# Squares of the latent rows: from ScalarE to VectorE in a decoder layer

**Profile.** The page is one execution under the profiler, slowest core; times in us unless marked ns, Lnnn a source line. Parts: engine busy times, 40 slices in busy tenths (PEclk is TensorE's granted clock), DMA queues, the critical chain, the costliest instruction groups (busy, mean ns, idle before and its releaser), DMA issues.

```text
span 3262.6 us, 50913 instructions; the slowest of 8 cores (3240.5 to 3262.6 us)
## 1 busy us (share of the span) xinstructions
PE 2892.6 (89%) x16873; PEld 1389.5 (43%) x17136; DVE 1153.4 (35%) x2072; ACT 1768.4 (54%) x2653; POOL 473.9 (15%) x422
## 2 busy tenths in 40 slices
PE   4789888888898878876689999999899999999997
PEld 1333233233233323221124444444466666666665
DVE  2553434224325343411212333333433434343332
ACT  2358798899766779878883232323323333232322
POOL 1101010010010101010002343434410101010101
PEclk9899999999998999977799999999999999999999
DMA  8634254151343915044012232223610101010010
GB/s 160 113 67 89 58 93 66 43 75 30 78 72 85 116 46 78 14 77 72 1 46 84 67 109 85 84 84 130 224 68 27 53 27 53 27 44 35 27 40 27
DMA packets 102279, 226.11 MB, mean 69 GB/s; under 512 B 6800, under 2 KB 42768, under 8 KB 99984
## 3 DMA queue, kind: packets, MB, share of 16 engines
q0 software_dynamic: 49952, 91.73, 17.4%
q1 hardware_dynamic: 52080, 131.11, 11.9%
HBM read 243.23 MB, written 71.30 MB: 96 GB/s over the span
## 4 chain that ended last, share of the span: by engine, by line
PE 73%; ACT 12%; issue 8%; DVE 4%; DMA 3%; POOL 0%; ACTq 0%; POOLq 0%; DVEq 0%; SPq 0%; another core or an unknown queue 0%
PE ps L1394 14%; PE ps L1426 13%; PE ps L1115 10%; PE ps L354 5%; PE ps L1119 5%; PE ps L1103 3%; ACT t_aT L656 3%; PE ps L517 3%; PE ps L513 3%; ACT t_ef L676 3%; PE ps L453 2%; PE ps L497 2%; PE ps L464 2%; PE ps L487 2%; ACT t_scr L668 2%
## 5 line engine op out<-in xcount | busy, mean ns | idle before, releaser
L1394 PE MATMUL ps<-t_h2T,t_wup 128*128 128x256 bf16 x4096 | 523.0, 273 | 0.5 <-ACT t_rl L1447 0.5
L1447 ACT ACTIVATE t_rl<-ps 128x256 bf16<-128x256 f32 x512 | 194.3, 383 | 590.9 <-PE ps L1394 575.2
L1426 PE MATMUL ps<-t_wdn,t_uT 128*128 128x512 bf16 x1936 | 498.6, 379 | 5.9
L1394 PEld LDWEIGHTS ps<-t_h2T,t_wup 128*128 128x128 bf16 x4096 | 399.5, 98 | 138.8 <-issue 0.7
L1510 DVE TENSOR_TENSOR t_uT<-t_rl 128x256 bf16<-128x256 bf16 x512 | 213.4, 424 | 570.6 <-ACT t_rl L1447 538.9
L1115 PE MATMUL ps<-t_hTc,t_wg 128*128 128x512 bf16 x1503 | 359.6, 379 | 1.9 <-issue 0.3
L1150 ACT ACTIVATE t_gt<-ps,t_cols 128x512 f32<-128x512 f32 x192 | 131.7, 687 | 406.5 <-PE ps L1115 406.4
L676 ACT ACTIVATE t_ef<-ps 128x1024 f32<-128x1024 f32 (+2 forms) x320 | 285.8, 893 | 121.2 <-PE ps L457 106.3
L658 ACT ACTIVATE t_aT<-ps 128x1024 bf16<-128x1024 f32 (+1 forms) x352 | 311.0, 903 | 70.9 <-PE ps L471 31.0
L656 ACT ACTIVATE t_aT<-ps 128x1024 bf16<-128x1024 f32 (+2 forms) x320 | 286.6, 896 | 87.3 <-PE ps L517 84.0
L354 PE MATMUL ps<-t_hT,t_wch 128*128 128x512 bf16 (+1 forms) x1180 | 293.0, 383 | 42.5 <-DMA t_wch<-w 20.6
(11 more groups left out here) (135 smaller groups left out, 3182.4 us busy)
## 6 DMA issues: line engine op xcount, KB each, us to landing
t_wch<-w POOLq DMA_DIRECT2D x144, 256.0 KB, 4.7
t_rx<-x SPq DMA_DIRECT2D x32, 512.0 KB, 6.5
out<-t_rx SPq DMA_DIRECT2D x32, 512.0 KB, 3.3
t_x<-out SPq DMA_DIRECT2D x16, 1024.0 KB, 5.1
out<-t_x SPq DMA_DIRECT2D x16, 1024.0 KB, 4.0
t_og<-oscr SPq DMA_DIRECT2D x8, 1536.0 KB, 10.5
t_xs<-x SPq DMA_DIRECT2D x16, 512.0 KB, 6.0
t_ef<-x SPq DMA_DIRECT2D x16, 512.0 KB, 5.5
```

The lines of the kernel that those rows point to most:

```text
L1394: m = e.matmul(ps[:, slot, 0:UT], wup[f // 4][:, k, (f % 4) * 128:(f % 4 + 1) * 128], h2T[n % 2][:, k, :], start=k == 0, stop=k == 7)
L1426: m = e.matmul(ps[:, 4 + z, :], uT[j % NU_T][:, tb * 128:(tb + 1) * 128], wdn[f // 4][:, f % 4, half * 512:(half + 1) * 512], start=f == 0 ...
L1447: e.activation(out=rl[i % 3][:], in_=ps[:, slot, 0:UT], func=AF.Relu).then_inc(ub.free[slot], 1)
```

**Old kernel.**

| | before |
|---|---|
| median of three runs | 3258.24 us |
| the profiled execution's own time | 3264.13 us |
| its span on the slowest core | 3262.6 us |
| TensorE matmul busy (PE) | 2892.6 us, 89% |
| ScalarE busy (ACT) | 1768.4 us, 54% |
| VectorE busy (DVE) | 1153.4 us, 35% |
| chain that ended last, share of the span | PE 73%, ACT 12%, DVE 4%, DMA 3% |

**Computes.**

```python
h = rms_norm(x, ln_mix_pre[l])
proj = jnp.einsum('bsd,de->bse', h, w_in[l])
c_q, c_kv, k_r, sb_qkv, q_m, gate_logits = jnp.split(proj, IN_SPLITS, axis=-1)
c_q = rms_norm(c_q, q_norm[l])      # 384 wide: chunks 0 to 2
...
c_kv = rms_norm(c_kv, kv_norm[l])   # 256 wide: chunks 3 and 4
```

**Patch.** VectorE now squares chunks 0 to 4 itself: after the copy to `cqkv` it waits for its own copy (a new semaphore, `s_ce`) and multiplies the bank by the copy into `sq`, and only then frees the bank. ScalarE's `square` and its place in the weave are gone. A latent chunk has one release instead of two and is no longer on the list `by_act`; the sums of squares still are. The buffers of the phase also move to other addresses in SBUF, and six small buffers of a later phase with them.

```diff
-    wch = [at("wch%d" % i, [128, 8, 128], BF16, 2.25 + 2 * i) for i in range(NW)]
-    w1v = at("w1v", [128, 8, 512], BF16, 10.25)
...
+    wch = [at("wch%d" % i, [128, 8, 128], BF16, 8.25 + 9 * i) for i in range(NW)]
+    sq = at("sq", [128, 3, TG], BF16, 14.25)
...
+    w1v = at("w1v", [128, 8, 512], BF16, 37.25)
+    cqkv = at("cqkv", [128, 5, TG], BF16, 45.25)
...
-                yield from chunk(("pj", n, j), TG, 2 if j < 5 else 1)
+                yield from chunk(("pj", n, j), TG)
...
-        def square(n, a, j):
-            slot, _, value = pj.at[("pj", n, j)]
-            e.wait_ge(pj.free[slot], value - 1)
-            if j == 0:
-                e.wait_ge(s_rope, 8 * (n + 1))
-            if j == 3:
-                e.wait_ge(pj.full, pj.at[("sumq", n)][1])
-            e.activation(out=sq[:, a, :], in_=ps[:, 6 + slot, :], func=AF.Square).then_inc(pj.free[slot], 1)
...
-            for j in (0, 1, 2):
-                yield ("fill", pj.at[("pj", n, j)][1])
-                square(n, j, j)
...
-            for j in (3, 4):
-                yield ("fill", pj.at[("pj", n, j)][1])
-                square(n, j - 3, j)
...
                 if j < 5:
-                    i = e.tensor_copy(out=cqkv[:, j, :], in_=z)
+                    e.tensor_copy(out=cqkv[:, j, :], in_=z).then_inc(s_ce, 1)
+                    if j == 3:
+                        e.wait_ge(pj.full, pj.at[("sumq", n)][1])
+                    e.wait_ge(s_ce, 5 * n + j + 1)
+                    i = e.tensor_tensor(out=sq[:, j % 3, :], in0=z, in1=cqkv[:, j, :], op=ALU.mult)
```

More of the change, by code:

```diff
@@ L192, in phase_a @@
     rstd = at("rstd", [128, 4], F32, 2.0625)
-    wch = [at("wch%d" % i, [128, 8, 128], BF16, 2.25 + 2 * i) for i in range(NW)]
-    w1v = at("w1v", [128, 8, 512], BF16, 10.25)
[L195 to L226, removed]
+    wuq = at("wuq", [128, 3, 1024], BF16, 2.25)
+    wch = [at("wch%d" % i, [128, 8, 128], BF16, 8.25 + 9 * i) for i in range(NW)]
@@ new lines, in phase_a @@
+    sq = at("sq", [128, 3, TG], BF16, 14.25)
+    wuk = at("wuk", [128, 2, 512], BF16, 23.5)
+    cs = at("cs", [128, TG], F32, 32.25)
+    w1v = at("w1v", [128, 8, 512], BF16, 37.25)
+    cqkv = at("cqkv", [128, 5, TG], BF16, 45.25)
+    xs01 = [at("xs%d" % i, [128, 1024], F32, a) for i, a in enumerate((28.25, 50.25))]
+    hT = at("hT", [128, 8, TG], BF16, 74.25)
+    wuv = at("wuv", [128, 2, 512], BF16, 86.25)
+    rq = at("rq", [128, TG], F32, 88.25)
+    rkv = at("rkv", [128, TG], F32, 90.25)
@@ new lines, in phase_a @@
+    SBK, SBV = {3: 54.25}, {3: 58.25}
+    LK, LV, LR = {3: 10.25}, {3: 19.25}, {3: 34.25}
+    for i, ks in enumerate((0, 1, 2, 4)):
+        SBK[ks], SBV[ks] = 92.25 + 8 * i, 96.25 + 8 * i
+        LK[ks], LV[ks], LR[ks] = 124.25 + 9.125 * i, 128.25 + 9.125 * i, 132.375 + 9.125 * i
+    sbk = [at("sbk%d" % i, [128, 4, TG], BF16, SBK[i]) for i in range(NSLOT)]
+    sbv = [at("sbv%d" % i, [128, 4, 512], BF16, SBV[i]) for i in range(NSLOT)]
+    kn = [at("kn%d" % i, [128, 4, TG], BF16, LK[i]) for i in range(NSLOT)]
@@ new lines, in phase_a @@
+    vm = [at("vm%d" % i, [128, 4, 512], BF16, LV[i]) for i in range(NSLOT)]
+    kr = [at("kr%d" % i, [128, TG], BF16, LR[i]) for i in range(NSLOT)]
+    sbq, qn, qr, qm = ([at("%s%d" % (name, i), [128, 4, TG], BF16, a) for i, a in enumerate(places)] for name, places in (
+        ("sbq", (62.25, 160.75)), ("qn", (66.25, 164.75)), ("qr", (70.25, 168.75)), ("qm", (82.25, 172.75))))
+    memK = at("memK", [128, 4, 256], BF16, 176.75)
+    memV = at("memV", [128, 2, 512], BF16, 178.75)
+    ef = [at("ef%d" % i, [128, 2, TG], F32, 180.75 + 4 * i) for i in range(2)]
@@ L227, in phase_a @@
+    scr = at("scr", [128, 4, 1024], BF16, 188.75)
+    aT = [at("aT%d" % i, [128, 2, TG], BF16, 196.75 + 2 * i) for i in range(3)]
+    nrm = at("nrm", [128, TG], F32, 202.75)
+    oc = at("oc", [128, TG], F32, 204.75)
+    yk = at("yk", [128, TG], BF16, 206.75)
     cq, ckv = cqkv[:, 0:3, :], cqkv[:, 3:5, :]
@@ L243, in phase_a @@
     s_w1v, s_pos = sem(nc, c["sems"], "s_w1v"), sem(nc, c["sems"], "s_pos")
-    s_hst = sem(nc, c["sems"], "s_hst")
+    s_hst, s_ce = sem(nc, c["sems"], "s_hst"), sem(nc, c["sems"], "s_ce")
     s_ost = {k: [sem(nc, c["sems"], "s_ost_%s%d" % (k, i)) for i in range(2)] for k in ("sb", "mem", "mla")}
@@ L1340, in phase_d @@
     junk = at("junkd", [128, 1024], BF16, 192.25)
-    ss, lnv, rstd, ssz, lnz, rsz = (at(name, [128, 2], F32, 206.5 + i / 32) for i, name in enumerate(
-        ("ssd", "lnvd", "rstdd", "ssz", "lnz", "rsz")))
+    ss, lnv, rstd, ssz, lnz, rsz = (at(name, [128, 2], F32, a) for name, a in (
+        ("ssd", 2), ("lnvd", 2.03125), ("rstdd", 2.0625), ("ssz", 2.1875), ("lnz", 2.21875), ("rsz", 0.21875)))
     units = [(b, u) for b in range(NBC) for u in range(S // UT)]
```

**Predicted.** In the attention phase no engine bounds alone: ScalarE and TensorE hand over to each other in every unit. From 3258 us, 12 us gained on ScalarE and 2 us charged for VectorE gave 3248 us, range 3234 to 3264.

**Outcome.** Run time went down by 0.53%.

The changed kernel took 0.9947 of the time of the one before, with a 95% interval of 0.9929 to 0.9966: about 17 us of 3258. Its profiled execution took 3236.85 us. (The medians of all six runs, 3256.74 us after and 3257.75 us before, are raised by executions in which one die ran at a lower clock; the ratio leaves those out.)

What follows compares the result with a forecast made beforehand.

Steps and rivals of the forecast that it cites:

- 3.0 us a group: Attention phase: ScalarE loses five squares per group, 3.0 us; groups 3, 4 and 7, projected at 94% ScalarE, gain 9 us.
- half for groups 2 and 6, nothing elsewhere: Groups 2 and 6, projected with ScalarE about 76% busy, gain half, 3 us; groups 0, 1 and 5 gain nothing.
- a bank is held longer: In projection, a bank is held for copy and product in a row instead of side by side; no price given.
- The charge of 2 us for VectorE: Attention phase: 40 products add 28 us to VectorE, mostly hidden in its idle time; 2 us charged.
- The way to a slower kernel: VectorE's copies and products delay additions that TensorE's prefix sums wait for: 24 us exposed, less 12 gained, 3270 us.

**Why the prediction was right, and where its sum was off.**

**The main cause is the work taken off ScalarE.** The attention phase works through eight groups of queries, numbered from 0, and while one group runs the next is projected. The forecast was 3248 us, 10 us less, because ScalarE sets the pace where the larger groups run and loses the squares there, five per group. Measured were about 17 us less, ratio 0.9947. When ScalarE was given 40 squares of a constant in their places, with VectorE squaring as in the change, the ratio went to 1.0004 (0.9990 to 1.0019). About 11 of the 17 us are won ahead of the last group, as the forecast has it; about 6 us (an estimate, worked out below) lie in the last group, by a term that the forecast did not have, and that they came out as a gain is luck. Two other parts of the change bring nothing: the new addresses alone, on the kernel before, gave 0.9998, and with TensorE's one-step hold after each latent chunk put back the groups kept their gain (group 3 181.2 us, against 181.4 with the change and 183.4 before).

**The step "3.0 us a group" was too large.** It took five squares at 0.597 us each as time won, 9 us for groups 3, 4 and 7, which are projected while groups 2, 3 and 6 run. The stick-breaking stretches of these three (from the second exponential of a group's first unit to that of its first memory unit, medians of the eight cores) shrank by 0.9, 2.0 and 1.6 us, 4.5 us together. ScalarE in order of time, while group 3 runs, in the kernel before shows why:

```profile
648.03 1.01 ACT L676 ACTIVATE t_ef<-ps 128x1024 f32<-128x1024 f32 x1
648.93 0.60 ACT L593 ACTIVATE t_sq<-ps 128x512 bf16<-128x512 f32 x1
649.41 1.03 ACT L656 ACTIVATE t_aT<-ps 128x1024 bf16<-128x1024 f32 x1
```

And in the changed kernel:

```profile
656.49 1.02 ACT L662 ACTIVATE t_ef<-ps 128x1024 f32<-128x1024 f32 x1
657.53 1.02 ACT L642 ACTIVATE t_aT<-ps 128x1024 bf16<-128x1024 f32 x1
```

From the first exponential to the second it is 1.38 us with the square between them and 1.04 us without, and so it is by the medians of groups 2, 3 and 6 on all cores: a square of 0.60 us costs 0.34 us. In the rows before, the square and the second exponential each begin some 0.1 us before the activation ahead has ended, and without the square there is a gap of 0.02 us instead. Five of these are 1.7 us. On the overlap the Trainium skill, "ScalarE: Activation LUTs", section "What ACT_TABLE_LOAD costs", says that back-to-back activations overlap by about 93 ns. The trace agrees: an exponential of 1.01 us is followed after 0.90 us, 0.11 us of overlap.

**The step "half for groups 2 and 6, nothing elsewhere" came out near enough only in the sum.** Timed from the beginning of a group to that of the next (medians of the eight cores), groups 1 and 5, in which groups 2 and 6 are projected, shrank by 1.3 and 0.6 us, 1.9 us against the 3 us put down. (The 76% that this step rests on was read for group 2 from 330 to 430 us, where none of its squares stands; they stand from 262 to 283 us, where the stretch from 230 to 330 us shows 79%.) Group 4, in which group 5 is projected and for which nothing was put down, shrank by 3.0 us (120.4 to 117.4 us); with the squares of a constant on ScalarE 1.4 us of this stayed, and why is open. Up to the beginning of group 7 the kernel won 9.0 us (1415.1 to 1406.1 us), against the 10 us net of the forecast: terms that were too large and one that was missing nearly cancelled.

**The step "a bank is held longer" was the wrong way round.** A bank is the part of PSUM into which TensorE projects a chunk, and which it can fill again only once it is emptied. The forecast took the copy and the square of before as running side by side on two engines. ScalarE's square waited for VectorE's copy, and for its own turn in ScalarE's work: it began 1.34 us after the end of the copy by the median, and the bank was held for 2.62 us. The product follows the copy after 0.10 us, and the bank is held for 1.49 us. It made no difference to the time: with the bank freed as early, but ScalarE loaded with squares of a constant, the ratio was 1.0004.

**The charge of 2 us for VectorE was not needed.** The products took 27.7 us. With ScalarE loaded as before, VectorE's products in place moved the whole by no more than the interval, 1.0004 (0.9990 to 1.0019). The way to a slower kernel, in which TensorE's prefix sums wait for additions delayed behind copy and product, did not come about: in the attention phase TensorE waited 3.7 us in all for the additions, before and after (core 1 of each).

**A term was missing: the last group.** The sum looked only at stretches in which squares stood. In the last group's stick-breaking stretch there are none, yet it went from 204.8 to 193.4 us in the two traces. The granted TensorE clock stood at 1.2 GHz for 98 us of it on one core before and for 62 us on one after (mean 0.76 and 0.84), and a unit (a pair of heads against one block of keys) takes 4.20 us at that level against 2.91 at 2.4 GHz. The 36 us less at the lower level are 36 / 4.20 units of 1.3 us each, 11 us.

What decides how long it stays low is the moment at which the group begins, measured against the clock's own falls and not from the start of the kernel: before, the clock first fell 2.0 to 3.0 us after the group's beginning on all eight cores, and with the change 0.7 to 0.8 or 3.3 to 3.5 us after it, while the cores of one execution begin the group up to 14 us apart. 1.3 us of repeated matmuls put near the end of group 6 of the changed kernel brought the first fall back to 2.2 to 3.0 us and the stretch to 204.8 us, with nothing changed inside it; 2.2 us of them in the kernel before moved the first fall to 0.4 to 0.8 or 3.3 us and shortened the stretch to 199.9 us. More TensorE work ahead of the group thus lengthened it once and shortened it once, so the amount of work is not the reason. That the relief of ScalarE ended in a good beginning is luck of this kernel's lengths.

A single trace overstates what it is worth: with the gain of the last group undone by the 1.3 us of matmuls the ratio was 0.9967, still 11 us faster than before, and the mean span of the cores, 3226.5 us with the change and 3243.7 before, rose by 7 us to 3233.6. So about 6 of the 17 us are the last group's, and 11 are what the forecast was about.

On the clock the Trainium skill, "TensorE: Matmul & The Clock Gate", section "What's actually happening", says that the throttled level is the default, that activity releases it, and that the window of activity is free-running and is not reset when a kernel starts. The traces agree in that the clock falls in the last group, where TensorE waits for ScalarE, and in that the same stretch, with the same instructions, takes from 188.0 to 200.3 us on the eight cores of one execution. Why all cores of one kernel meet the first fall at the same one or two moments, and why one moment is followed by less time at the lower level than another, no run here shows.

**What to carry to other kernels.**

Price an instruction that is taken off a busy engine by how much sooner its neighbour begins, read from the rows in order of time, and not by its duration: here 0.34 us instead of 0.60. Where TensorE waits for another engine and its granted clock moves between its two levels, a small shift ahead can outweigh much of a change: here 1.3 us of added work took back 7 of 17 us. Compare such a stretch by its granted clock before a gain is put down to the code. To learn which engine's relief paid, give the work back to that engine alone, with nothing waiting for it.

**What the runs showed of the hardware that was not expected.**

A unit of the last group took 2.91 us at the full clock and 4.20 us at the lower one; its stretch varied from 188.0 to 212.2 us over the cores of the two executions, with the same instructions in it and the granted clock between 0.88 and 0.72. Adding 2.2 us of matmuls ahead of it made it 5 us shorter. How long it took went with when the clock first fell after its beginning: a median of 204 us over the 32 cores of seven traced executions on which this was 1.8 to 3.0 us, and 195 us over the other 24. A square of 0.60 us between two exponentials of ScalarE cost 0.34 us.
